# Experts in whole, cross output by tiles, router logits with tokens on partitions

## The chip, the cores and the metric

One core of a Trainium2 chip runs the kernel, in float32. The metric is the device time of one execution in microseconds (us). The kernel before took 1678.66 us, the median of three runs (1677.26 to 1680.45). TensorE (PE) multiplies matrices; VectorE (DVE), ScalarE (ACT) and GpSimd (POOL) work element by element; SyncE (SP) issues the loads of weights. PSUM, where TensorE writes, has eight banks of 512 columns.

## The reference

Two residual networks one after the other on 256 tokens of width 1024. The change touches the second half of the first: memory cross attention and a mixture of experts.

```python
h = h + memory_cross_attention(rms_norm(h, cross_norm), mem_n, w_xq, w_xk, w_xv, w_xo)   # 4 heads of 128
h = h + hierarchical_moe(rms_norm(h, moe_norm), ...)

# hierarchical_moe: 4 groups of 4 experts, the best group, two experts in it
g_prob = softmax(hf @ w_rg + b_rg);  grp = argmax(g_prob);  p_grp = g_prob[grp]
e_logits = (hf @ w_re + b_re)[group grp]              # 4 numbers a token
top_p, top_i = top_k(softmax(e_logits), 2)
gate = p_grp * top_p / sum(top_p)
y[token] = sum over its two experts of gate * (silu(x @ w_gate[e]) * (x @ w_up[e])) @ w_down[e]
# w_gate, w_up: 16 x 1024 x 512;  w_down: 16 x 512 x 1024
```

Around it stand a first mixer (forgetting attention and gated linear attention), and behind it four gated feed-forward layers of width 2816, a differential and a neighborhood attention.

## The kernel before

**Products in split float32.** A float32 matrix product is made of three products of a shorter format: each operand is split in a high half (the value rounded, float32r) and a low half (the rest). `products` issues high x high, high x low and low x high. All weights come as 284 *chunks* of 128 x 2048 float32, 1 MB each, through a ring of 6 raw buffers and 3 split buffers. For each chunk n: SyncE loads it in two transfers of 512 KB once the chunk six before is split (line 460); ScalarE makes the high half once TensorE has used chunk n-3 (`hi`, L1345); VectorE makes columns 0 to 1279 of the low half (`lo`, L1739) and GpSimd columns 1280 to 2047 (`lo`, L2434), both once the high half is there. Every engine does its instructions in the order written, so a split waits behind whatever stands ahead of it on its engine. The order is written out by hand; semaphores tell one engine of another's work.

**Tokens.** The 256 tokens are two tiles of 128 (t = 0, 1). Activations stand with tokens on partitions; before a product TensorE *turns* (transposes) them, four blocks of 128 into one PSUM bank, ScalarE copies the high half to `x_hi` (`take_turn`, L1370) and VectorE the low half to `x_lo` (L1766).

**Cross output.** After the last unit of cross attention `out_projection("cross_out")` warms TensorE with 13 products of zeros, turns tile 0, does both its chunks, turns tile 1, does both its chunks. `residual` on VectorE adds the sum to `x` (L1962), multiplies by the gain of the next norm into `y` (L1970), and takes turns between. ScalarE squares `x` (L1364), GpSimd makes the inverse root (L2454, L2455).

**Router.** `small` (L1105 to 1107) computes the logits with the 20 router columns on partitions and both tiles' tokens on columns, VectorE copies them out (L2283), and `small_turn` turns them back to tokens on partitions (L1115). For each tile, one after the other, VectorE then takes the best group (L2295 to 2300), later the best two experts and their gates (L2321 to 2340). Each small step waits for the one before (`link`).

**Windows.** For each group a *window* of 128 slots holds the tokens that chose it: TensorE ranks the tokens (L845 to 849), VectorE builds 0/1 matrices `pick` (L2313), `gather` (L786) multiplies the gained tokens (`y_hi`, `y_lo`) by `pick` for two windows at a time in four quarters. ScalarE (L1534) and VectorE (L2029) split them into `window_x`. `pick` with `gates` gives the gate of each slot (L862); `pick` turned (L854) is for the way back. (A window of more than 128 tokens has a branch of its own, not taken here.)

**Experts' loop.** Each expert is cut in two groups of 256 hidden columns, 32 groups g. Chunks per group: two of gate and up (512 rows by 256 + 256 columns), one of down (256 rows by 1024 columns). TensorE's `step(g)`: first half of gate/up of g+1, turn of the hidden tile of g (L815), second half of gate/up of g+1, down of g (L826 to 828). Banks 0 and 1 take gate and up of even and odd groups. ScalarE: silu of g+1 (L1539), high half of the turned hidden tile (L1544); VectorE: gate times silu times up (L2040), low half (L2045). After a window's eight groups its sum is split (`slot_y`, L1563, L2062), multiplied by the turned `pick` (`scatter`, L797) and added to `x` (L2073). In the middle `gather` runs again for windows 2 and 3.

Of the kernel before, what the change touches and what calls it, by code (L numbers as in the profile page):

```python
# [115 lines left out]

CORES = ["fox", "cross", "diff", "na"]
# [53 lines left out]
def two_blocks(nc, a, out):  # L171
    with ExitStack() as ctx:
# [45 lines left out]
        junk = fb[:, 0:D]  # L218

# [51 lines left out]
        w_router_parts = [region_r(10832 + 160 * i, 160).rearrange("p (k c) -> p k c", k=KD) for i in range(2)]  # L271
        routerT = region(11152, S)[0:20, :]
# [179 lines left out]
        def _(sp):  # L452
# [18 lines left out]

            def swiglu(name):
# [39 lines left out]
            swiglu("moe")  # L512
# [17 lines left out]
        def _(pe):  # L530
# [50 lines left out]

            def projection(name, between=None, ready=None, behind={}):
# [34 lines left out]
            def out_projection(name, ready, by_halves=False):  # L617
                count = SUM_SRC[name][1]

                def piece(i, t):  # L620
# [5 lines left out]
                    for k in range(2):  # L626
                        for half in range(2):
# [4 lines left out]
                                            i == count - 1 and k == 1)  # L632
                    if t == 0 and i == count - 1:
# [37 lines left out]
                for i in range(count - 2):  # L671
                    for t in range(NT):
                        piece(i, t)
                for t in range(NT):
                    for i in (count - 2, count - 1):
                        piece(i, t)
# [89 lines left out]
            def experts():  # L766
# [3 lines left out]
                def gather(w, quarters):  # L770


                    for q in quarters:
                        if w == 0:
                            pe.wait_ge(pick_ready, NT * 2)
                            pe.wait_ge(gained_lo, 1)
# [24 lines left out]
                def gate_up_half(n, w, g, half, it=None):  # L801
                    weights(n, it)
                    if half == 0 and g % 16 == 0:
                        pe.wait_ge(gathered_lo, 4 * (w // 2) + 4)
                    for k in range(4):
                        c = slice(512 * k, 512 * k + 512)
                        xh, xl = window_x[w]
                        last = products(psum[:, g % 2, :], xh[:, 4 * half + k, :], xl[:, 4 * half + k, :], w_hi[:, n % SPLIT, c],
                                        w_lo[:, n % SPLIT, c], half == 0 and k == 0, half == 1 and k == 3)
                    last.then_inc(weights_used, 1)  # L810

                def turn_hidden(g, it=None):
                    pe.wait_ge(hid_done, shifted(NT * (g + 1), it, 2 * NT))
                    for f in range(2):
                        last = pe.transpose(psum[:, g % 2, f * P:f * P + P], hid[:, g % 2, 0, f * P:f * P + P], ident)  # L815
                    last.then_inc(hid_turned, 1)

                def down_sum(n, w, g, it=None):
                    weights(n, it)
                    pe.wait_ge(hid_lo, shifted(g + 1, it, 2))  # L820
                    for f in range(2):
                        for half in range(2):
                            c = slice(1024 * f + 512 * half, 1024 * f + 512 * half + 512)
                            bank = psum[:, 4 + 2 * (w % 2) + half, :]
                            hh, hl = (h[:, g % 2, f, 0:P] for h in (h_hi, h_lo))
                            pe.matmul(bank, hh, w_hi[:, n % SPLIT, c], start=False, stop=False, skip_group_check=True)  # L826
                            pe.matmul(bank, hh, w_lo[:, n % SPLIT, c], start=False, stop=False, skip_group_check=True)
                            last = pe.matmul(bank, hl, w_hi[:, n % SPLIT, c], start=False, stop=False, skip_group_check=True)
                    last.then_inc(weights_used, 1)

                def step(w, g, it=None, gathers=False):
                    n, w_next = base + 2 + 3 * g, (g + 1) // 8
                    gate_up_half(n, w_next, g + 1, 0, it)
                    if gathers:
                        gather(2, (0, 1))
                    turn_hidden(g, it)
                    gate_up_half(n + 1, w_next, g + 1, 1, it)
                    if gathers:
                        gather(2, (2, 3))
                    down_sum(n + 2, w, g, it)  # L840
# [9 lines left out]
                gather(0, range(4))  # L850
                pe.wait_ge(pick_ready, NT * WINDOWS)
                for w in range(WINDOWS):
                    for t in range(NT):
                        last = pe.transpose(psum[:, 6 + w // 2, (w % 2) * 256 + t * P:(w % 2) * 256 + t * P + P],  # L854
                                            pick[:, w, t, :].bitcast(F32), ident)
                last.then_inc(pick_turned, 1)
                gate_up_half(base, 0, 0, 0)
                gate_up_half(base + 1, 0, 0, 1)
# [5 lines left out]
                last.then_inc(slotv_done, 1)  # L864
                pe.wait_ge(slotv_out, 1)
# [1735 lines left out]
```

## Time and profile before

| What | Value |
|---|---|
| Profiled execution | 1678.64 us, span 1676.9 us from first to last instruction, mean granted TensorE clock 0.976 |
| TensorE (PE) busy | 1562.6 us, 93% |
| VectorE, ScalarE, GpSimd busy | 876.4, 801.9, 920.1 us |
| Chain that ended last, by engine | PE 69%; POOL 12%; DVE 7%; issue 7%; ACT 5% |
| its largest lines | L532, L534, L533 (TensorE products) 46%; L2434 (GpSimd split) 12% |
| GpSimd busy tenths, slices 1 to 16 of 40 | 4446 3227 9989 9945 |
| DMA busy tenths, the same slices | 9531 3227 9989 9946 |
| Loads of expert weights | 64 of gate, 64 of up, 64 of down, 512 KB each |

The span is cut in 40 slices of 41.9 us; the digits give the busy share in tenths, 9 for 90% or more. The chain of waits is followed back from the last instruction, at each step to what released it. "issue" is time in which the engine waited for nothing that the profile shows. Times in all rows below count from the span's start. A busy share says that an engine was occupied, not that it was the bound: idle time of an engine off the path costs nothing.

### The profile page before, as it was taken

To read this page: it belongs to the slowest core of one execution; us is meant where nothing else is said; L and a number is where in the kernel's file an instruction comes from. 1 tells how busy PE (TensorE), PEld (TensorE's weight loads), DVE (VectorE), ACT (ScalarE), POOL (GpSimd) and SP (SyncE) were. 2 spreads that over 40 slices of the span, in tenths; PEclk is the share of its full clock that TensorE was granted. 3 is DMA by queue.
4 is the path that set the end of the run, shared out by engine and by line. 5 is a ranking of instruction groups with operands and counts; after the bars stand their busy time and mean duration, and the time that the engine had idled before them with its cause. 6 is when DMAs were issued, how large, how long until landed. Compare 5 with 4: busy or idle time off the path is not lost.

```text
span 1676.9 us, 21421 instructions
## 1 busy us (share of the span) xinstructions
PE 1562.6 (93%) x7369; PEld 1250.0 (75%) x7369; DVE 876.4 (52%) x1077; ACT 801.9 (48%) x942; POOL 920.1 (55%) x416
## 2 busy tenths in 40 slices
PE   6898986999999979999898999998999999999998
PEld 5676764777777758888676688886888777878886
DVE  4564547777777753333556533335333475653333
ACT  4543333677666643444447444444343445453433
POOL 4446322799899945555433355554555443145553
PEclk9999997999999999999999999999999999999999
DMA  9531322799899946555451475554555454145550
GB/s 330 192 138 51 121 72 88 251 342 342 300 345 332 343 153 203 191 184 193 158 175 51 163 261 177 196 180 162 190 184 192 151 201 151 33 160 196 178 172 26
DMA packets 218849, 315.60 MB, mean 188 GB/s; under 512 B 14480, under 2 KB 170784, under 8 KB 218656
## 3 DMA queue, kind: packets, MB, share of 16 engines
q1 hardware_dynamic: 212832, 301.21, 53.0%
q10 hardware_dynamic: 5952, 13.52, 2.3%
q8 instruction: 41, 0.67, 0.2%
q14 instruction: 24, 0.20, 0.0%
HBM read 313.65 MB, written 1.05 MB: 188 GB/s over the span
## 4 chain that ended last, share of the span: by engine, by line
PE 69%; POOL 12%; DVE 7%; issue 7%; ACT 5%; DMA 1%; ACTq 0%; SPq 0%; POOLq 0%; DVEq 0%
PE psum L532 16%; PE psum L534 15%; PE psum L533 15%; POOL sb_w_lo L2434 12%; PE psum L716 5%; PE psum L718 5%; PE psum L717 5%; ACT sb_w_hi L1345 2%; ACT sb_fb L1364 2%; PE psum L1051 1%; PE psum L705 1%; DVE sb_w_lo L1739 1%; PE psum L973 1%; ACT sb_x_hi L1370 1%; DVE sb_x L1959 1%
## 5 line engine op out<-in xcount | busy, mean ns | idle before, releaser
L2434 POOL TENSOR_TENSOR sb_w_lo<-sb_raw,sb_w_hi 128x768 fp32r<-128x768 f32 x284 | 852.0, 3015 | 576.2 <-ACT sb_w_hi L1345 576.1
L1739 DVE TENSOR_TENSOR sb_w_lo<-sb_raw,sb_w_hi 128x1280 fp32r<-128x1280 f32 x284 | 498.2, 1755 | 389.6 <-ACT sb_w_hi L1345 389.1
L1345 ACT ACTIVATE sb_w_hi<-sb_raw 128x2048 fp32r<-128x2048 f32 x284 | 542.0, 1912 | 230.4 <-PE psum L718 114.8
L532 PE MATMUL psum<-sb_w_hi,sb_x_hi 128*128 128x512 f32 x1344 | 541.3, 403 | 34.0 <-DVE sb_x_lo L1766 19.6
L534 PE MATMUL psum<-sb_w_hi,sb_x_lo 128*128 128x512 f32 x1344 | 528.0, 393 | 0.0
L533 PE MATMUL psum<-sb_w_lo,sb_x_hi 128*128 128x512 f32 x1344 | 527.1, 392 | 0.0
L532 PEld LDWEIGHTS psum<-sb_w_hi,sb_x_hi 128*128 128x128 f32 x1344 | 254.6, 189 | 103.8 <-DVE sb_x_lo L1766 25.6
L534 PEld LDWEIGHTS psum<-sb_w_hi,sb_x_lo 128*128 128x128 f32 x1344 | 254.3, 189 | 55.3
L533 PEld LDWEIGHTS psum<-sb_w_lo,sb_x_hi 128*128 128x128 f32 x1344 | 255.3, 190 | 49.8
L716 PE MATMUL psum<-sb_w_hi,sb_h_r 128*128 128x512 f32 x352 | 137.6, 391 | 0.4
L718 PE MATMUL psum<-sb_w_hi,sb_h_r 128*128 128x512 f32 x352 | 137.0, 389 | 0.0
L717 PE MATMUL psum<-sb_w_lo,sb_h_r 128*128 128x512 f32 x352 | 137.0, 389 | 0.0
L1501 ACT ACTIVATE sb_h_r<-psum 128x512 fp32r<-128x512 f32 x44 | 26.3, 599 | 167.4 <-PE psum L705 167.4
L2000 DVE TENSOR_TENSOR sb_h_r<-psum,sb_h_r 128x512 fp32r<-128x512 f32 x44 | 30.4, 692 | 125.0 <-ACT sb_h_r L1501 125.0
L1495 ACT ACTIVATE sb_fb<-psum,sb_rstd 128x256 f32<-128x256 f32 x88 | 41.3, 474 | 104.3 <-PE psum L534 104.2
L1370 ACT ACTIVATE sb_x_hi<-psum 128x512 fp32r<-128x512 f32 x50 | 28.4, 597 | 124.5 <-PE psum L560 109.2
L2454 POOL TENSOR_SCALAR sb_vtmp<-sb_sums 128x1 f32<-128x1 f32 x34 | 8.3, 243 | 133.0 <-ACT sb_fb L1364 132.7
L716 PEld LDWEIGHTS psum<-sb_w_hi,sb_h_r 128*128 128x128 f32 x352 | 66.1, 188 | 15.5 <-issue 2.1
L1994 DVE SCALAR_TENSOR_TENSOR sb_fb<-psum,sb_rstd,sb_fb 128x256 f32<-128x256 f32 x88 | 41.9, 480 | 66.8 <-ACT sb_fb L1495 66.8
L718 PEld LDWEIGHTS psum<-sb_w_hi,sb_h_r 128*128 128x128 f32 x352 | 66.1, 188 | 13.8
L717 PEld LDWEIGHTS psum<-sb_w_lo,sb_h_r 128*128 128x128 f32 x352 | 66.1, 188 | 13.5
L1766 DVE TENSOR_TENSOR sb_x_lo<-psum,sb_x_hi 128x512 fp32r<-128x512 f32 x50 | 32.9, 685 | 49.4 <-ACT sb_x_hi L1370 49.0
(293 smaller groups left out, 1416.2 us busy)
## 6 DMA issues: line engine op xcount, KB each, us to landing
sb_raw<-ffn_wg SPq DMA_DIRECT2D x88, 512.0 KB, 3.7
sb_raw<-ffn_wu SPq DMA_DIRECT2D x88, 512.0 KB, 4.6
sb_raw<-ffn_wd SPq DMA_DIRECT2D x88, 512.0 KB, 4.1
sb_raw<-w_expert_gate SPq DMA_DIRECT2D x64, 512.0 KB, 3.7
sb_raw<-w_expert_up SPq DMA_DIRECT2D x64, 512.0 KB, 4.8
sb_raw<-w_expert_down SPq DMA_DIRECT2D x64, 512.0 KB, 4.2
sb_raw<-w_in SPq DMA_DIRECT2D x24, 512.0 KB, 11.4
sb_raw<-diff_w_in SPq DMA_DIRECT2D x24, 512.0 KB, 4.4
```

The lines of the kernel that those rows point to most:

```text
L532: pe.matmul(bank, xh, wh, start=first, stop=False)
L533: pe.matmul(bank, xh, wl, start=False, stop=False)
L534: return pe.matmul(bank, xl, wh, start=False, stop=last)
L716: pe.matmul(bank, hh, w_hi[:, n % SPLIT, c], start=False, stop=False, skip_group_check=True)
L717: pe.matmul(bank, hh, w_lo[:, n % SPLIT, c], start=False, stop=False, skip_group_check=True)
L718: last = pe.matmul(bank, hl, w_hi[:, n % SPLIT, c], start=False, stop=final and f == 1, skip_group_check=True)
L1345: act.activation(w_hi[:, n % SPLIT, :], raw[:, n % RAW, :], ACT.Copy).then_inc(hi_done, 1)
L1370: act.activation(x_hi[:, t, 4 * kk:4 * kk + 4, :], psum[:, turn_bank(name, i), :].rearrange("p (k c) -> p k c", k=4), ACT.Copy, scale=subl ...
L1495: act.activation(silu[:, par, t, :], psum[:, 2 * par + t, 0:GROUP], ACT.Silu, scale=rstd[:, NORM_AT[name], t:t + 1]).then_inc(silu_done, 1)
L1739: dve.tensor_tensor(w_lo[:, n % SPLIT, 0:LO_V], raw[:, n % RAW, 0:LO_V], w_hi[:, n % SPLIT, 0:LO_V].bitcast(F32), ALU.subtract).then_inc(l ...
L1994: dve.scalar_tensor_tensor(hid[:, par, t, :], psum[:, 2 * par + t, GROUP:2 * GROUP], scale, silu[:, par, t, :], ALU.mult, ALU.mult).then_i ...
L2434: pool.tensor_tensor(w_lo[:, n % SPLIT, LO_V:CHUNK], raw[:, n % RAW, LO_V:CHUNK], w_hi[:, n % SPLIT, LO_V:CHUNK].bitcast(F32), ALU.subtrac ...
```

## The change

- **Experts in whole.** The loop runs over 16 experts instead of 32 groups. Four chunks of gate and up (256 rows by 512 + 512 columns, so each transfer reads full rows of the weight matrix) and two of down. Gate goes to bank 0, up to bank 1, the turned hidden tile to bank 2, with one pair for all experts. TensorE's step: turn of expert e, four gate/up chunks of e+1, two down chunks of e. ScalarE's silu and VectorE's product are 512 wide and stand behind the high and low half of one more chunk. After a scatter TensorE waits for VectorE's first addition, as bank 2 is then free for the turn.
- **Split of the experts' chunks** between VectorE and GpSimd: 1408 and 640 columns instead of 1280 and 768, for the 96 chunks of the experts alone (`lo_cut`).
- **Cross output by tiles.** The turn of tile 0 moves into the attention, ahead of its last unit's product; tile 1's turn comes between tile 0's two chunks; the turns of the next norm's input go between and into tile 1's chunks. The warming products go.
- **Router.** The logits come with tokens on partitions: 128 tokens of `x` are the stationary side, 40 columns (high and low half of the 20 router columns) the moving side. No copy out and no turning back. The products of a tile's halves follow its turns. The steps of the routing on VectorE take both tiles in one operation. The split of the gained tokens (`y_hi`, `y_lo`) goes ahead of the routing, tile by tile.
- **Order around it.** `pick` is turned after the gates' product; three of expert 0's gate/up chunks go ahead of both. Chunk splits move to fit.

```diff
+def lo_cut(n):
+    return LO_V + 128 if START["moe"] <= n < START["ffn1_0"] else LO_V
...
+                    return [(i, w[e].rearrange("e (k p) c -> p (e k) c", p=P)[:, 2 * c:2 * c + 2, :], 2)
+                            for i, w in enumerate((gate, up))]
...
+                if name == "cross_out":
+                    pe.wait_ge(turn_lo, TURN_BASE["cross_y"] + 1)
+                    piece(0, 0)
+                    turn_at("cross_y", 1)
+                    piece(1, 0)
+                    pe.wait_ge(turn_lo, TURN_BASE["cross_y"] + 2)
+                    piece(0, 1)
+                    turn_at("moe", 0)
+                    piece(1, 1, lambda: turn_at("moe", 1))
+                    return
...
                 def step(w, e, it=None, gathers=False):     # TensorE
+                    n, w_next = base + 4 + 6 * e, (e + 1) // 4
+                    turn_hidden(e, it)
+                    gate_up(n, w_next, e + 1, 0, it)
+                    gate_up(n + 1, w_next, e + 1, 1, it)
                     if gathers:
+                        pe.wait_ge(hid_lo, 2 * (e + 1))
                         gather(2, (0, 1))
+                    gate_up(n + 2, w_next, e + 1, 2, it)
                     if gathers:
                         gather(2, (2, 3))
+                    gate_up(n + 3, w_next, e + 1, 3, it)
+                    down_sum(n + 4, w, e, it)
...
                 gather(0, range(4))
+                for c in range(3):
+                    gate_up(base + c, 0, 0, c)
...
                     if w:
                         scatter(w - 1)
+                        pe.wait_ge(scatter_taken, NT * (w - 1) + 1)
...
+            def route_logits(t, half):
+                pe.wait_ge(turn_lo, TURN_BASE["moe"] + 2 * t + half + 1)
+                for k in range(4 * half, 4 * half + 4):
+                    pe.matmul(psum[:, 4, 64 * t:64 * t + 40], x_hi[:, t, k, :], w_router_both[:, k, :],
+                              start=k == 0, stop=False, skip_group_check=True)
+                    last = pe.matmul(psum[:, 4, 64 * t:64 * t + 20], x_lo[:, t, k, :], w_router_both[:, k, 0:20],
+                                     start=False, stop=k == KD - 1, skip_group_check=True)
...
                 def step(e, it=None, gathers=False):        # ScalarE
+                    n = base + 4 + 6 * e
                     hi(n + 2, it)
+                    take_hidden(e, it)
+                    hi(n + 3, it)
+                    hi(n + 4, it)
...
+                    hi(n + 6, it)
+                    gated(n, (e + 1) // 4, e + 1, it)
+                    hi(n + 7, it)
...
+            split_through(START["moe"])                      # ScalarE, after cross attention
+            for t in range(NT):
+                take_turn("moe", 2 * t)
+                take_turn("moe", 2 * t + 1)
+                act.wait_ge(resid_done, NT + t + 1)
+                square("moe", t, x[:, t, :])
+                act.activation(y_hi[:, t, :], y[:, t, :], ACT.Copy).then_inc(gained_hi, 1)
+                if t == 0:
+                    split_through(START["moe"] + 1)
...
                 def step(e, it=None, gathers=False):        # VectorE
+                    lo(n + 6, it)
+                    hidden((e + 1) // 4, e + 1, it)
+                    lo(n + 7, it)
...
-            for t in range(NT):                              # VectorE, routing: per tile before
-                v = rt[:, t, :]
-                link(dve.tensor_copy(g8[:, 0:4], v[:, 0:4]))
-                link(dve.max(top, g8))
...
+            dve.tensor_tensor(hot, spread(iota4.unsqueeze(1), [4]), spread(both(68, 69), [4]), ALU.is_equal).then_inc(hot_ready, 1)
+            split_through(START["moe"] + 1)
...
+            link(dve.tensor_tensor(by_group, both(4, 20).rearrange("p t (g e) -> p t g e", g=4),
+                                   spread(hot.unsqueeze(3), [4, 4]), ALU.mult))
...
-                pool.tensor_tensor(w_lo[:, n % SPLIT, LO_V:CHUNK], raw[:, n % RAW, LO_V:CHUNK], ...
+                pool.tensor_tensor(w_lo[:, n % SPLIT, lo_cut(n):CHUNK], raw[:, n % RAW, lo_cut(n):CHUNK], ...
```

## Rows read from the trace of the kernel before

**Rows 1.** Chain of waits in order of time: start us, us, what.

```profile
321.41 2.63 POOL sb_w_lo L2434
...
428.62 2.30 POOL sb_w_lo L2434
```

**Rows 2.** Groups by line, 320 to 430 us (last: whole span): busy, mean ns | idle.

```profile
L2434 POOL TENSOR_TENSOR sb_w_lo<-sb_raw,sb_w_hi 128x768 fp32r<-128x768 f32 x37 | 113.4, 3103 | 0.0
...
L1345 ACT ACTIVATE sb_w_hi<-sb_raw 128x2048 fp32r<-128x2048 f32 x37 | 70.8, 1913 | 10.0 <-PE psum L828 10.0
...
L2476 POOL TENSOR_TENSOR sb_y<-sb_y,sb_arena 128x512 f32<-128x512 f32 x2 | 2.5, 1272 | 0.2
```

**Rows 3.** Order of time, TensorE: start us, us, engine, line, what, count.

```profile
367.07 0.39 PE L534 MATMUL psum<-sb_w_hi,sb_x_lo 128*128 128x512 f32 x1
...
367.55 0.47 PE L532 MATMUL psum<-sb_w_hi,sb_x_hi 128*128 128x512 f32 x1
...
368.32 0.39 PE L532 MATMUL psum<-sb_w_hi,sb_x_hi 128*128 128x512 f32 x1
...
370.14 0.39 PE L534 MATMUL psum<-sb_w_hi,sb_x_lo 128*128 128x512 f32 x1
```

**Rows 4.** Order of time, VectorE and GpSimd, 253 to 275 us.

```profile
253.57 1.82 POOL L2434 TENSOR_TENSOR sb_w_lo<-sb_raw,sb_w_hi 128x768 fp32r<-128x768 f32 x1 [0.86 <-ACT sb_w_hi L1345]
253.90 2.04 DVE L1970 TENSOR_TENSOR sb_y<-sb_x,sb_gain 128x512 f32<-128x512 f32 x1
...
258.57 0.69 DVE L1970 TENSOR_TENSOR sb_y<-sb_x,sb_gain 128x512 f32<-128x512 f32 x1
...
267.10 1.49 DVE L1739 TENSOR_TENSOR sb_w_lo<-sb_raw,sb_w_hi 128x1280 fp32r<-128x1280 f32 x1 [3.38 <-ACT sb_w_hi L1345]
267.14 3.11 POOL L2434 TENSOR_TENSOR sb_w_lo<-sb_raw,sb_w_hi 128x768 fp32r<-128x768 f32 x1 [0.89 <-ACT sb_w_hi L1345]
...
272.66 2.29 DVE L2303 TENSOR_TENSOR sb_arena_r<-sb_y,sb_arena_r 128x2048 fp32r<-128x2048 f32 x1
```

**Rows 5.** Order of time, TensorE, from cross attention to the experts.

```profile
237.30 1.67 PE L566 MATMUL psum<-sb_zeros 128*128 128x512 bf16 x7
...
240.83 0.50 PE L532 MATMUL psum<-sb_w_hi,sb_x_hi 128*128 128x512 f32 x1
...
261.24 1.11 PE L560 MATMUL psum<-sb_const,sb_y 128*128 128x128 f32 x4 [0.81 <-DVE sb_y L1970]
...
268.99 0.30 PE L1115 MATMUL psum<-sb_const,sb_arena 20*128 20x20 f32 x2 [0.51 <-DVE sb_arena L2283]
...
277.04 5.96 PE L786 MATMUL psum<-sb_arena_r 128*128 128x256 f32 x32 [2.06 <-DVE sb_arena_r L2313]
...
284.63 0.47 PE L532 MATMUL psum<-sb_w_hi,sb_x_hi 128*128 128x512 f32 x1 [0.76 <-DVE sb_x_lo L2029]
...
294.87 3.54 PE L862 MATMUL psum<-sb_gates,sb_arena_r 128*128 128x17 f32 x16 [4.54 <-DVEq L2341]
...
306.34 0.39 PE L826 MATMUL psum<-sb_w_hi,sb_h_r 128*128 128x512 f32 x1
```

**Rows 6.** Order of time, VectorE: where the routing of the first tile begins.

```profile
284.40 0.22 DVE L2321 TENSOR_SCALAR sb_arena<-sb_arena 128x4 f32<-128x4 f32 x1
```

**Rows 7.** Order of time: VectorE's additions after a scatter; TensorE's last expert product.

```profile
429.93 2.34 DVE L2073 TENSOR_TENSOR sb_x<-sb_x,psum 128x1024 f32<-128x1024 f32 x2
...
596.83 0.39 PE L828 MATMUL psum<-sb_w_hi,sb_h_r 128*128 128x512 f32 x1
```

**Rows 8.** Stretches: length, busy time and count of five engines, PEclk, DMA share, GB/s.

```profile
360.00:380.00 20.00, 19.66 (x85) 14.64 (x84) 14.71 (x12) 14.63 (x13) 20.00 (x8) 1.00 1.00 340
...
36.00:44.00 8.00, 8.00 (x37) 6.38 (x36) 2.94 (x6) 1.92 (x1) 3.61 (x2) 1.00 1.05 386
```

**Rows 9.** Order of time: silu and hidden product of one group, in the experts' loop.

```profile
379.83 0.48 ACT L1539 ACTIVATE sb_fb<-psum,sb_arena 128x256 f32<-128x256 f32 x1 [0.62 <-PE psum L534]
...
380.94 0.47 DVE L2040 SCALAR_TENSOR_TENSOR sb_fb<-psum,sb_arena,sb_fb 128x256 f32<-128x256 f32 x1
```

More of the change, by code:

```diff
@@ L470, in out_projection, with experts, gate_up_rows @@
                     load(START[name] + i, full_rows(w, 2 * OUT_ORDER.get(name, range(count))[i]))
+            def experts():
+                n = START["moe"]
+                gate, up = (a[w][0] for w in ("w_expert_gate", "w_expert_up"))
+                def gate_up_rows(e, c):
+                    return [(i, w[e].rearrange("e (k p) c -> p (e k) c", p=P)[:, 2 * c:2 * c + 2, :], 2)
+                            for i, w in enumerate((gate, up))]
+                for c in range(4):
+                    load(n + c, gate_up_rows(slice(0, 1), c))
+                with sp.Fori(0, 15) as it:
+                    for c in range(4):
+                        load(n + 4 + c, gate_up_rows(bass.ds(it + 1, 1), c), it)
+                    for g in range(2):
+                        load(n + 8 + g, down("moe", g, it), it)
+                for g in range(2):
+                    load(n + 94 + g, down("moe", 30 + g, None))
             def swiglu(name):
@@ L511, in _ @@
             out_projection("cross_out")
[L512 removed]
+            experts()
             swiglu("ffn1_0")
@@ L632, in piece @@
                                             i == count - 1 and k == 1)
+                        if k == 0 and between is not None:
+                            between()
                     if t == 0 and i == count - 1:
@@ L799, in scatter, with gate_up @@
                         last.then_inc(scattered, 1)
-                def gate_up_half(n, w, g, half, it=None):
+                def gate_up(n, w, e, c, it=None):
                     weights(n, it)
[L803 to L809, printed above, removed]
-                    last.then_inc(weights_used, 1)
@@ L812, in turn_hidden @@
[L812 to L829, printed above, removed]
@@ L1098, in attention @@
                         turn_one({"fox": "mix_y", "na": "na_y"}[name], n - len(units) + 2)
+                    if name == "cross" and n == len(units) - 1:
+                        turn_at("cross_y", 0)
                 apply(len(units) - 1)
@@ L2284, in _ @@
-            dve.wait_ge(logits_done, 4)
-            dve.wait_ge(rstd_ready, NT * (NORM_AT["moe"] + 1))
+            split_through(START["moe"])
+            i = NORM_AT["moe"]
+            dve.wait_ge(gain_landed[i % 2], 16 * (i // 2 + 1))
+            dve.wait_ge(turned, TURN_BASE["moe"])
+            for t in range(NT):
+                if t == 0:
+                    dve.wait_ge(sum_t0, SUM_AT["cross_out"] + 1)
+                else:
+                    dve.wait_ge(weights_used, START["moe"])
+                for half in range(2):
+                    c = slice(512 * half, 512 * half + 512)
+                    added = dve.tensor_tensor(x[:, t, c], x[:, t, c], psum[:, 4 + 2 * t + half, :], ALU.add)
+                    if half == 0:
+                        link(added)
+                    else:
+                        resid[0] += 1
+                        added.then_inc(resid_done, 1)
+                        dve.wait_ge(resid_done, resid[0])
+                    dve.tensor_tensor(y[:, t, c], x[:, t, c], gain[:, i % 2, c], ALU.mult).then_inc(turn_src, 1)
+                take_turn("moe", 2 * t)
+                take_turn("moe", 2 * t + 1)
@@ new lines, in _, with best @@
+            link(last)
+            dve.sem_inc(logits_out, 1)
+            link(dve.tensor_copy(both(24, 28), both(0, 4)))
+            def best(c0):
+                for t in range(NT):
+                    last = dve.max(rt[:, t, 40:48], rt[:, t, c0:c0 + 8])
+                link(last)
+                for t in range(NT):
+                    last = dve.max_index(rt[:, t, 48:56].bitcast(U32), rt[:, t, 40:48], rt[:, t, c0:c0 + 8])
+                link(last)
+            best(24)
+            dve.tensor_scalar(both(64, 65), both(40, 41), -1.0, None, ALU.mult).then_inc(route_in, 1)
```

302 lines of the change are left out of this document (160 added, 142 removed).

## The prediction

> **What bounds the kernel now.** I read the page first. Its chain of waits ends mostly on TensorE everywhere, except in one stretch: from about 302 to 582 us, the experts, it runs through GpSimd's low-half splits (line L2434) one after the other. There its splits follow each other every (428.62 - 321.41) / 35 = 3.06 us [rows 1]. Then I read that stretch by lines. GpSimd is never idle: 37 splits in 110 us, none waiting, 3.10 us each by the record; ScalarE's high halves take 1.91 of every 3.06 us and wait for TensorE [rows 2], so ScalarE has room. TensorE is nearly full, but not the bound: its 512-column products follow each other by (370.14 - 368.32) / 8 = 0.2275 us [rows 3], so a chunk of 12 costs 2.73 us, and a turn of a hidden tile (two transposes) adds 367.55 - 367.07 - 0.23 = 0.25 us [rows 3]. Three chunks and a turn: 8.44 us of TensorE against 3 x 3.06 = 9.18 us of GpSimd.
>
> Why 3.06 us? The two subtractions that split a chunk, VectorE's 1280 columns and GpSimd's 768, each read two SBUF tensors and hold each other up. GpSimd alone takes 1.82 us; started beside VectorE's it takes 3.11, and VectorE's is not lengthened (1.49). Where GpSimd started first, a VectorE product of 0.69 us took 2.04 [rows 4]. So they take turns: per chunk about 3.11 - 1.82 = 1.3 us for VectorE's turn, and the rest of 3.06, about 1.75, for GpSimd's. That sum, not either engine, is the limit.
>
> Before the experts lies a thin stretch: from the end of cross attention to the experts' steady state TensorE mostly waits for small vector work. I read its order of time on each engine for the marks below.
>
> **The change part by part.** All sums are against the profiled execution: span 1676.9, time 1678.6 us, practically the median of the three runs (1678.66).
>
> *The split of the experts' chunks, 1408/640 columns.* VectorE: 2048 columns took 2.29 us and 1280 took 1.49 [rows 4], so 1.04 ns a column; 128 more cost 0.13. GpSimd: 768 took 1.82 [rows 4], 512 took 1.27 [rows 2], so 2.1 ns a column; 128 fewer save 0.27. If they take turns, a chunk goes from 3.06 to 3.06 + 0.13 - 0.27 = 2.92 us. If GpSimd's record alone scaled (3.06 x 640 / 768), it would be 2.55, and TensorE would set the pace at 2.82. Below nothing would be a loss of 0.13, if only VectorE's turn grew. I take 2.92, since the rows show the blocking. The Trainium skill (SBUF — State Buffer, "Who interferes with whom") calls this pair of ports an exclusive lock: whoever starts first has it for the whole instruction and the other waits. By that rule moving columns pays only the difference of the two rates (2.92), by plain scaling of the record 2.55; the 3.11, 1.82 and 2.04 us above side with the lock.
>
> *Experts in whole.* Products, transposes, loads and splits keep their number: six chunks an expert instead of twice three. ScalarE's and VectorE's small operations are halved in count at double width. Their engines are not the bound, so I count nothing for that. The gate and up weights now come as full rows of 512 columns instead of 256, so a piece of memory is 2 KB instead of 1 KB.
>
> The loop's time: after the first four gate/up chunks there are 92 chunks left in both kernels. Before, the fourth is done at 306.34 and the last at 596.83 + 0.39 = 597.2 [rows 5, 7]: 290.9 us. At 3.06 the 92 chunks are 281.5, and 9.4 us are stretches where TensorE did something else (scatter, gather, the tail). TensorE's own floor: 92 x 2.73 = 251.2, turns 31 x 0.25 = 7.8, three scatters of 8 products, 5.5, and, estimated, 3.6 for the gather (32 products of half the width) and 4 for clearing banks and the tail: 272. After: 92 x 2.92 + 9.4 = 278. Two new waits are added. After a scatter TensorE waits for VectorE's first addition (bank 2 now belongs to the turn): scatter's first half 0.9, addition 2.34 / 2 = 1.2 [rows 7], behind a split, so 0.5 to 1.5 us, three times, say 3. Behind that wait stand the turn and the next expert's chunks. The turn of expert e now comes before the next expert's first chunk; its cover is below, and I put 0 to 5 us on it, 2 taken, in the sum. Part of the 3 lies in the 9.4 already and in slack (272 against 278), so I take 1: 279 to 280, a gain of about 11 us. Bounds: 0 (loop stays at 3.06) and 18 (TensorE's floor).
>
> *From cross attention to the fourth chunk.* Marks before, and where I expect them, each by its own chain with the durations of before.
> First product of the cross output: 240.83. Today 13 warming products and a turn stand ahead of it from 237.30 [rows 5]. The turn of tile 0 goes ahead of the last score product and its split under it, so it starts at about 237.7: 3.1 us earlier. By tiles, tile 1's turn hides under tile 0's products.
> Logits: before, the last turn starts as the residual ends, at 261.24, then come 24 router matmuls and two turns back, done at 268.99 + 0.3 [rows 5]. After, VectorE has one split less ahead of tile 1's residual (1.5 us) and no GpSimd split against it (the 2.04 against 0.69 of [rows 4]: 1.3), so with the 3.1 from the start and about 1 from tile 1's products, which no turn interrupts, the residual ends near 254.5. The two tiles' logits are 32 small matmuls, of which only the last 8 (1 to 2 us) follow the last turn, and no turning back. But ScalarE's third turn stands behind a square and a copy of 1024 columns (each half of 1.91 [rows 2]) and a high half (1.91), of which some 2 us count. Logits at about 259.5: 9.5 us earlier.
> Gather: 277.04 [rows 5]. Between logits and gather there are today 7.8 us, with the 2.29 us low half of the gained input [rows 4] that moves ahead of the logits. Both tiles in one operation saves about 1.5. But a weight split of 1.6 is put there, half covered by the ranking. I take 266.5: 10.5 earlier.
> First expert product: 284.63 [rows 5], after 32 gather matmuls, 8 transposes and the wait for the last quarter. After, transposes stand later and the first chunk needs two quarters: 272.4, 12.2 earlier.
> Routing: VectorE spent 284.40 to 294.8 on it [rows 6], tile by tile, some 2 x 21 instructions of 0.25 us, and TensorE waited 4.54 us for it [rows 5]. For both tiles at once it is 16 or so steps: 3.5 to 4 us, then a split of 1.6 that the third chunk waits for, so TensorE waits about 1.6.
> Fourth chunk: added is an open end at expert 0, whose turn now waits for ScalarE's and VectorE's hidden work with nothing beside it, some 2.5 us. Chunk by chunk (four of 2.73, gates' small matmuls and pick's transposes 2.7, the former alone 3.54 today [rows 5], waits 1.6 and 2.5) this gives about 291.5, against 306.34 + 0.25: 15 us earlier. Bounds: 6 (only the cross start and one of the later savings survive, as when TensorE is at its lower clock for longer) and 19 (no wait at all).
>
> Sum: 15 + 11 = 26, less 2 for the turn's cover: 24 us. 1678.6 - 24 = 1654.6.
>
> **The rivals.**
> *Loads are the bound behind the lock.* In the loop the DMA engines are busy all the time (share 1.00) at 340 GB/s, and a chunk of 1.05 MB every 3.06 us is just that [rows 8]. If this is a ceiling, the loop gains nothing: 1678.6 - 15 = 1664. For it: the share. Against: 386 GB/s with pieces of 2 KB in the opening [rows 8], which is what gate and up become, and GpSimd never waited for a load. 2.92 us a chunk needs 359 GB/s. The Trainium skill (HBM Reference, "Specifications") gives a core about 358 GB/s when its pair shares the memory and some 425 alone; by the first a chunk would take 2.93. The 386 shows that this run is not held at the first.
> *The turn is no longer covered: slower.* Before, the silu starts as soon as its last product is out (379.83) and the hidden product is done at 381.4 [rows 9], 1.7 us after it, with 5.5 us of chunks to cover it. After, a high half (1.91) stands ahead of the silu and a split ahead of the hidden product, and both are double width (0.47 becomes 0.75): 0.1 + 1.9 + up to 1.5 for the port + 1.5 + 0.75 = 4.5 to 5.7 us, against two down chunks, 5.5. If the split comes later than this, every expert pays. The change turns slower when the uncovered part passes 24 / 15 = 1.6 us for each of 15 experts; with 2.3 us it costs 35 and gives 1690. For it: the margin falls from 3.8 us to nearly none, and there is no second pair of banks. Against: the chain has no other member, and at 2.92 the port has less queue than at 3.06.
> *The front part gives back most.* If TensorE's clock stays low through gather and the first chunks, or ScalarE's queue holds up tile 1, 6 us remain there: 1678.6 - 6 - 9 = 1664.
>
> **How the numbers follow.** Forecast as summed, 1646 to 1662: 0.70. Loads or port keep 3.06 (1664): 0.13. Front part mostly lost (1664): 0.11. Uncovered turn (1690): 0.04. Something unnamed that leaves it within 0.2% or slower: 0.02. 0.2% is 3.4 us, about what can be told from no change. Faster 0.94, same 0.02, slower 0.04. Low end: the loop at TensorE's floor, 15 + 18 = 33, so 1645; high end 1668, which takes in both weaker cases with 4 us to spare.
>
> **What would show it.** After: GpSimd's split about 2.9 us apart or with gaps filled by TensorE; VectorE's near 1.62 us where unblocked; chunks of TensorE back to back with waits under 0.3 us at the turns; load rate about 355 GB/s. First cross output product at 237.7, gather near 266.5, fourth chunk near 291.5, last chunk near 571. Wrong if GpSimd stays at 3.06 without a gap, if a turn waits over a microsecond for VectorE's hidden product in the loop, or if loads land after ScalarE wants them.

## The result, and the profile after

The changed kernel took 1650.09 us (median of 4 runs, 1648.62 to 1652.63) against 1677.96 us (median of 4, 1675.65 to 1680.45): a ratio of 0.9837 with a 95% interval of 0.982 to 0.9854, so 24 to 30 us less. The forecast was 1654.6, a gain of 24.0.

First the page of the changed kernel: part 4, the chain that ended last, and two rows of part 5.

```profile
PE 82%; DVE 7%; ACT 5%; issue 3%; POOL 2%; DMA 1%; ACTq 0%; SPq 0%; DVEq 0%; POOLq 0%
...
L2539 POOL TENSOR_TENSOR sb_w_lo<-sb_raw,sb_w_hi 128x768 fp32r<-128x768 f32 (+1 forms) x284 | 838.0, 2965 | 571.3 <-ACT sb_w_hi L1410 571.1
L1811 DVE TENSOR_TENSOR sb_w_lo<-sb_raw,sb_w_hi 128x1280 fp32r<-128x1280 f32 (+1 forms) x284 | 502.6, 1771 | 381.7 <-ACT sb_w_hi L1410 380.8
```

GpSimd's share of the chain fell from 12% to 2%. Its split is L2539 now, VectorE's L1811, ScalarE's high half L1410. TensorE's products are L558 to L560, the turn of the hidden tile L859, the down products L873 to L875.

Next, order of time on TensorE from cross attention to the loop (start us, us, engine, line, what, count, the wait ahead of it). These answer to [rows 5].

```profile
233.87 1.16 PE L1104 MATMUL psum<-sb_hidden,sb_arena 128*128 128x128 f32 x8
235.16 0.50 PE L558 MATMUL psum<-sb_w_hi,sb_x_hi 128*128 128x512 f32 x1
...
263.45 6.01 PE L826 MATMUL psum<-sb_arena_r 128*128 128x256 f32 x32 [1.69 <-DVE sb_arena_r L2421]
269.30 0.40 PE L558 MATMUL psum<-sb_w_hi,sb_x_hi 128*128 128x512 f32 x1
...
275.83 0.50 PE L558 MATMUL psum<-sb_w_hi,sb_x_hi 128*128 128x512 f32 x1 [0.90 <-DVE sb_w_lo L1811]
...
287.62 0.66 PE L859 MATMUL psum<-sb_const,sb_fb 128*128 128x128 f32 x4 [2.94 <-DVE sb_fb L2111]
288.03 0.52 PE L558 MATMUL psum<-sb_w_hi,sb_x_hi 128*128 128x512 f32 x1
288.34 0.63 PE L559 MATMUL psum<-sb_w_lo,sb_x_hi 128*128 128x512 f32 x1
288.77 0.63 PE L560 MATMUL psum<-sb_w_hi,sb_x_lo 128*128 128x512 f32 x1
```

The first row is the last unit of cross attention. It stands 2.4 us earlier than its counterpart of before (236.31), and nothing of the change lies ahead of it but one turn. The reason is TensorE's clock in a stretch ahead of the change. One row of the windows view for the kernel before, then one for the kernel after (us, busy time and count of PE, PEld, DVE, ACT and POOL, granted clock, DMA share, GB/s):

```profile
224.00:228.00 4.00, 3.17 (x9) 2.28 (x8) 1.28 (x2) 0.27 (x1) 0.00 (x0) 0.50 0.88 296
```

```profile
224.00:228.00 4.00, 3.08 (x14) 2.45 (x15) 2.40 (x4) 1.50 (x7) 0.00 (x0) 1.00 0.91 321
```

A granted clock of 0.50 is the lower of the two levels, 1.2 GHz. In the runs below, which share the code up to there with or without the change, it was anything from 0.50 to 1.00 in this stretch, and the last unit came between 231.06 and 236.79 us: the low stretches move from run to run, so this is chance and no gain. I therefore count all marks from that last unit (236.31 and 233.87).

| Mark, us after attention's last unit | before | after | moved | forecast |
|---|---|---|---|---|
| first product of the cross output | 4.5 | 1.3 | -3.2 | -3.1 |
| logits done (turned back, before) | 33.0 | 21.5 | -11.5 | -9.5 |
| gather | 40.7 | 29.6 | -11.2 | -10.5 |
| first expert product | 48.3 | 35.4 | -12.9 | -12.2 |
| fourth chunk done (after: and expert 0's turn) | 70.0 | 54.2 | -15.9 | -15 |
| last chunk of the experts done | 360.9 | 337.4 | -23.6 | -24 |
| first product of the next layer | 375.3 | 352.0 | -23.4 | |

So 23.4 us come from where the change is. Of the 27.2 by which the two profiled spans differ (1676.9 and 1649.7), 2.4 lie ahead of it and 1.4 behind it, in code that it leaves alone.

The steady loop: windows view of the kernel after, and GpSimd's group by line in the same stretch (busy, mean ns | idle). They answer to [rows 8] and [rows 2].

```profile
300.00:340.00 40.00, 39.99 (x174) 30.87 (x173) 31.68 (x19) 28.86 (x20) 40.00 (x15) 1.00 1.01 362
...
L2539 POOL TENSOR_TENSOR sb_w_lo<-sb_raw,sb_w_hi 128x640 fp32r<-128x640 f32 x15 | 43.8, 2957 | 0.0
```

GpSimd is never idle, and it is still the pace. Two successive copies of a turned hidden tile on ScalarE give the time of an expert, 326.07 - 308.51 = 17.56 us, or 2.93 us a chunk:

```profile
308.51 0.58 ACT L1608 ACTIVATE sb_h_r<-psum 128x512 fp32r<-128x512 f32 x1
326.07 0.58 ACT L1608 ACTIVATE sb_h_r<-psum 128x512 fp32r<-128x512 f32 x1
```

PE shows 39.99 of 40 us busy here and yet isn't the bound: a record lasts 0.39 us where products follow each other by 0.23, so a product that starts 0.39 us after the one before, as at 318.32 us, leaves no gap. The count beside the busy time tells it, 174 products here against 181 in a run below that isn't held up.

### The profile page after: what moved, and what is told of

Read it like the earlier page. It is cut to its first block, busy times and chain, and to the rows that moved or that the text cites. A ratio compares the mean times of both kernels' runs of the same rounds, so it can differ in the third digit from the quotient of the medians.

```text
span 1649.7 us, 21113 instructions
## 1 busy us (share of the span) xinstructions
PE 1546.0 (94%) x7347; PEld 1244.3 (75%) x7362; DVE 869.3 (53%) x1016; ACT 798.0 (48%) x910; POOL 907.8 (55%) x416
## 4 chain that ended last, share of the span: by engine, by line
PE 82%; DVE 7%; ACT 5%; issue 3%; POOL 2%; DMA 1%; ACTq 0%; SPq 0%; DVEq 0%; POOLq 0%
PE psum L558 18%; PE psum L560 18%; PE psum L559 18%; PE psum L756 5%; PE psum L758 5%; PE psum L757 5%; ACT sb_w_hi L1410 2%; PE psum L873 2%; PE psum L875 2%; PE psum L874 2%; POOL sb_w_lo L2539 2%; ACT sb_fb L1429 1%; PE psum L1104 1%; PE psum L745 1%; PE psum L1026 1%
## 5 line engine op out<-in xcount | busy, mean ns | idle before, releaser
L2539 POOL TENSOR_TENSOR sb_w_lo<-sb_raw,sb_w_hi 128x768 fp32r<-128x768 f32 (+1 forms) x284 | 838.0, 2965 | 571.3 <-ACT sb_w_hi L1410 571.1
L1811 DVE TENSOR_TENSOR sb_w_lo<-sb_raw,sb_w_hi 128x1280 fp32r<-128x1280 f32 (+1 forms) x284 | 502.6, 1771 | 381.7 <-ACT sb_w_hi L1410 380.8
L1410 ACT ACTIVATE sb_w_hi<-sb_raw 128x2048 fp32r<-128x2048 f32 x284 | 542.6, 1914 | 285.0 <-PE psum L560 143.9
L558 PE MATMUL psum<-sb_w_hi,sb_x_hi 128*128 128x512 f32 x1344 | 538.7, 401 | 32.0 <-DVE sb_x_lo L1838 18.2
L560 PE MATMUL psum<-sb_w_hi,sb_x_lo 128*128 128x512 f32 x1344 | 527.1, 392 | 0.0
L558 PEld LDWEIGHTS psum<-sb_w_hi,sb_x_hi 128*128 128x128 f32 x1344 | 254.3, 189 | 98.5 <-DVE sb_x_lo L1838 23.7
L560 PEld LDWEIGHTS psum<-sb_w_hi,sb_x_lo 128*128 128x128 f32 x1344 | 254.3, 189 | 55.1
## 6 DMA issues: line engine op xcount, KB each, us to landing
sb_raw<-w_in SPq DMA_DIRECT2D x24, 512.0 KB, 11.5
```

The lines of the kernel that those rows point to most:

```text
L558: pe.matmul(bank, xh, wh, start=first, stop=False)
L560: return pe.matmul(bank, xl, wh, start=False, stop=last)
L1410: act.activation(w_hi[:, n % SPLIT, :], raw[:, n % RAW, :], ACT.Copy).then_inc(hi_done, 1)
L1811: dve.tensor_tensor(w_lo[:, n % SPLIT, 0:lo_cut(n)], raw[:, n % RAW, 0:lo_cut(n)], w_hi[:, n % SPLIT, 0:lo_cut(n)].bitcast(F32), ALU.subtr ...
L2539: pool.tensor_tensor(w_lo[:, n % SPLIT, lo_cut(n):CHUNK], raw[:, n % RAW, lo_cut(n):CHUNK], w_hi[:, n % SPLIT, lo_cut(n):CHUNK].bitcast(F3 ...
```

## Experiments

"Loop" is the time from the end of the fourth chunk (for experts in whole, of expert 0's turn) to the end of the last down chunk, 92 chunks. It was 290.9 us before and 283.2 after. The ten runs below stand beside medians of 1676.8 to 1677.0 us for the kernel before.

### The split alone, and the split varied

First, the kernel before with `lo_cut` alone:

```diff
+def lo_cut(n):
+    return LO_V + 128 if START["moe"] <= n < START["ffn1_0"] else LO_V
```

> The kernel before with one part of the change, the split of the experts' chunks at 1408/640 columns. Turns at the port: a chunk of the loop costs 3.06 + 0.13 - 0.27 = 2.92 us, so 92 chunks give 9 to 13 us, 1665 to 1669 us. Loads as ceiling (pieces of 1 KB, 340 GB/s, 3.06 us a chunk): no gain, 1678, GpSimd with gaps. GpSimd's record scaling with its columns (2.55): TensorE's pace, 2.82, 18 us, 1660.

Measured: 1666.91 us, ratio 0.9943 (0.993 to 0.9957), 10.0 us less. Loop 304.15 to 584.19: 280.0, down 10.9. The loads still came in pieces of 1 KB, at 358 GB/s from 340 to 380 us. So neither loads nor experts in whole are needed for the loop's gain, and GpSimd's record doesn't simply scale with its columns.

Second, the kernel after with the split put back (`LO_V` for all chunks):

> The kernel after with the experts' split put back to 1280/768. Turns at the port: 17.5 us an expert becomes 18.4, the run 10 to 13 us longer, 1660 to 1663. If experts in whole, with their 2 KB pieces, had brought the loop's gain: no change, 1650.

Measured: 1662.89 us, 12.8 more than the kernel after. Loop 293.1. An expert took 18.4 us, the 6 x 3.06 of before. So with the old split experts in whole make the loop 2.2 us longer than before (293.1 against 290.9). The 14.0 us by which this run still beats the kernel before lie in the front (15.3 us less up to expert 0's turn). How much of that needs experts in whole, and how much is the order around them, no run separates.

Third, further the same way (`LO_V + 256`, 1536/512):

> The kernel after with the split at 1536/512. Turns at the port: 2.92 - 0.14 = 2.78 us a chunk, 16.7 us an expert, level with TensorE (6 x 2.73 + 0.25 = 16.6): 8 to 12 us shorter, 1638 to 1642. Loads as ceiling at the 355 to 362 GB/s that the loop after moved: no gain, 1650, GpSimd with gaps and ScalarE waiting for loads.

Measured: 1646.60 us, loop 275.5. In the loop it is nearly as expected, 7.7 us less than after, with an expert in 16.9 us. The run gained only 3.5, where 8 to 12 were expected: its profile gives 4 us back behind the experts (1067.9 us from the next layer's first product to the end, 1063.9 in the kernel after), in code that is the same. Its row of the same window:

```profile
300.00:340.00 40.00, 40.00 (x181) 32.76 (x180) 29.30 (x20) 30.12 (x20) 39.65 (x15) 1.00 1.02 373
```

373 GB/s at a DMA share of 1.02: a share of 1.00 at 340 GB/s [rows 8] was no ceiling.

Fourth, all but 16 columns on VectorE (`CHUNK - 16`):

> The kernel after with the experts' low halves all but whole on VectorE, 2032/16 columns. Turns at the port: VectorE's 2.28 and GpSimd's small one some 0.2, with the two hidden operations 0.24 a chunk: 2.7 us a chunk, so TensorE's pace, 16.6 to 16.8 us an expert, 1637 to 1641; nobody needs GpSimd. If two engines at work side by side were what makes the split fast: VectorE alone would be later than the two, and the run slower than 1650. Loads as ceiling: 1650.

Measured: 1646.31 us, where 1637 to 1641 were expected; loop 276.7, an expert in 16.8 us. With GpSimd all but left out the loop is within 1.2 us of 1536/512, and 6.5 faster than with 640 columns on it. Order of time of both engines in this run, GpSimd first:

```profile
321.12 2.31 POOL L2539 TENSOR_TENSOR sb_w_lo<-sb_raw,sb_w_hi 128x16 fp32r<-128x16 f32 x1 [0.41 <-ACT sb_w_hi L1410]
323.85 0.22 POOL L2539 TENSOR_TENSOR sb_w_lo<-sb_raw,sb_w_hi 128x16 fp32r<-128x16 f32 x1 [0.42 <-ACT sb_w_hi L1410]
...
321.08 2.28 DVE L1811 TENSOR_TENSOR sb_w_lo<-sb_raw,sb_w_hi 128x2032 fp32r<-128x2032 f32 x1 [0.44 <-ACT sb_w_hi L1410]
323.27 0.75 DVE L2111 SCALAR_TENSOR_TENSOR sb_fb<-psum,sb_arena,sb_fb 128x512 f32<-128x512 f32 x1
323.93 2.27 DVE L1811 TENSOR_TENSOR sb_w_lo<-sb_raw,sb_w_hi 128x2032 fp32r<-128x2032 f32 x1
```

Sixteen columns take GpSimd 2.31 us when VectorE's split of 2.28 started 0.04 ahead of it, and 0.22 when it is first (VectorE's split of that chunk starts at 323.93, as the hidden product keeps it busy). That is the turn-taking itself, with the size of the waiting instruction out of the way.

### The front, two parts undone

The first turn of the cross output put back behind the attention:

```diff
-                    if name == "cross" and n == len(units) - 1:
-                        turn_at("cross_y", 0)
...
+                    keep_warm(turn_bank("cross_y", 0), 7)
+                    turn_at("cross_y", 0)
+                    keep_warm(turn_bank("cross_y", 3), 6)
                     pe.wait_ge(turn_lo, TURN_BASE["cross_y"] + 1)
```

> The kernel after with the cross output's first turn back behind the attention, warmed by 13 products of zeros as before. By the prediction's sum the first cross output product comes 3.1 to 3.2 us later and all marks behind it as much: 1653. Rival: the chain to the logits runs through VectorE's residual and hides a part, 0 to 1.5 us.

Measured: 1662.55 us (1657.96 to 1667.62), 12.5 more, where 3 were expected. (The profile is of the execution of 1667.62.) In its place the edit costs what was expected: counted from attention's last unit, the first cross output product moves from 1.3 to 4.5 us, the first expert product from 35.4 to 39.2, the next layer's first product from 352.0 to 355.5. The rest lies behind: 1074.3 us from there to the end, against 1063.9. The windows view of this run around one change of layer, and (second fence) around the same change in the kernel after, which comes earlier. The windows aren't cut alike; from the products of zeros there (1317.09 and 1306.47 us) to the next layer's third chunk (1340.95 and 1328.09) it is 23.9 us here and 21.6 in the kernel after:

```profile
1315.00:1350.00 35.00, 28.85 (x118) 21.63 (x119) 23.72 (x21) 14.48 (x16) 12.70 (x12) 0.90 0.38 126
```

```profile
1305.00:1335.00 30.00, 24.58 (x114) 18.43 (x114) 22.58 (x20) 13.26 (x16) 12.69 (x11) 1.00 0.42 134
```

Nothing of the edit is there. That TensorE's clock was lower in later layers is shown (mean of the whole execution 0.972, in the kernel after 0.981); why it was so in this kernel more than in others stays open.

The routing's steps tile by tile again, as for the first of them:

```diff
-            best(24)
-            dve.tensor_scalar(both(64, 65), both(40, 41), -1.0, None, ALU.mult).then_inc(route_in, 1)
+            for t in range(NT):
+                link(dve.tensor_copy(one(t, 24, 28), one(t, 0, 4)))
+                best(t, 24)
+                ins = dve.tensor_scalar(one(t, 64, 65), one(t, 40, 41), -1.0, None, ALU.mult)
```

> The kernel after with the routing's steps taken tile by tile again, all else kept. Some 4 small operations more of 0.2 to 0.3 us ahead of the ranking and some 13 more of 0.2 behind the gather: gather 1 to 1.5 us later, third chunk of expert 0 another 2.5 to 3 later, run +3.5 to +4.5 us, 1654. Rival: the second half lies beside the two chunks that need no routing, and only the first counts: +1.2.

Measured: 1658.98 us, 8.9 more. The gather is 1.1 later, as expected. Behind it TensorE's wait for the third chunk grows from 0.90 to 5.96 us, twice what was expected, and the products after that wait run at half clock for a while. At the next layer the kernel is 7.5 us late. VectorE's and GpSimd's order of time says why the second half cost double:

```profile
279.19 0.16 DVE L2446 RECIPROCAL sb_arena<-sb_arena 128x1 f32<-128x1 f32 x1
279.39 1.48 DVE L2447 TENSOR_TENSOR sb_arena<-sb_arena,sb_rstd 128x1 f32<-128x1 f32 x1
280.90 0.16 DVE L2448 TENSOR_TENSOR sb_arena<-sb_arena 128x1 f32<-128x1 f32 x1
281.09 0.17 DVE L2449 TENSOR_TENSOR sb_arena<-sb_arena 128x8 f32<-128x8 f32 x1
281.29 1.38 DVE L2450 TENSOR_TENSOR sb_arena<-sb_arena 128x4 f32<-128x4 f32 x1
...
279.30 1.54 POOL L2548 TENSOR_TENSOR sb_w_lo<-sb_raw,sb_w_hi 128x640 fp32r<-128x640 f32 x1 [17.89 <-ACT sb_w_hi L1410]
281.10 1.55 POOL L2548 TENSOR_TENSOR sb_w_lo<-sb_raw,sb_w_hi 128x640 fp32r<-128x640 f32 x1 [0.26 <-ACT sb_w_hi L1410]
```

A product of one column, 0.16 us otherwise, takes 1.48 because GpSimd's split started 0.09 us before it. The longer chain of small steps runs into two splits that the short one is done before: 1.48 + 1.38 - 2 x 0.16 = 2.5 of the 5 us.

### The cover of the turn

VectorE's hidden product one split later:

```diff
                     lo(n + 6, it)
-                    hidden((e + 1) // 4, e + 1, it)
                     lo(n + 7, it)
+                    hidden((e + 1) // 4, e + 1, it)
```

> The kernel after with VectorE's hidden product put one split later, behind the low half of the expert's last chunk. In the loop after, the product is done 0.8 us ahead of TensorE's turn. A split of 1.6 to 2.2 us ahead of it uncovers the turn by 0.8 to 1.4 us or more; GpSimd's slack of 0.65 us an expert can't take it, as the chunks behind the turn stop too. By the prediction's rival: 15 x 1.1 to 2.2 = 17 to 33 us slower, 1667 to 1683. If the turn had cover from elsewhere: 1650.

Measured: 1690.02 us, ratio to before 1.0083 (1.0069 to 1.0097): slower than before by 13 us, and by 40 against the kernel after, more than expected; the loop took 321.1 us instead of 283.2. TensorE's waits in the loop (us in total, times, longest us), then its window:

```profile
PE psum L859 <- DVE sb_fb L2111: 20.3, 11, 2.0
...
300.00:340.00 40.00, 35.95 (x152) 28.08 (x151) 26.03 (x16) 24.93 (x17) 34.64 (x13) 0.96 0.89 314
```

Eleven waits, 1.85 us each on average, are half of it. Behind seven of them some eight products follow each other by 0.43 us instead of 0.23, the lower clock; behind the other four (three of 1.54 us, one of 2.00) none does. That is another 7 x 8 x 0.2 = 11 us, an estimate from these rows (0.96 granted on average in the window, 1.00 in the kernel after), which the expectation left out. In the kernel after the product ends at 304.90 + 0.74 = 305.64 and the turn starts at 306.49: 0.85 us of cover, as thin as the prediction said.

```profile
304.90 0.74 DVE L2111 SCALAR_TENSOR_TENSOR sb_fb<-psum,sb_arena,sb_fb 128x512 f32<-128x512 f32 x1
```

### The open end of expert 0, and a faster version

```diff
+                gate_up(base + 3, 0, 0, 3)
                 for w in range(WINDOWS):
                     for t in range(NT):
                         last = pe.transpose(psum[:, 6 + w // 2, ...       # turn of pick
-                gate_up(base + 3, 0, 0, 3)
...
                 split_through(base + 4)                                    # ScalarE
-                act.wait_ge(pick_turned, 1)
-                act.activation(pickT...
+                act.activation(rt[:, 0, 80:81], iota4[:, 0:1], ACT.Silu)   # loads the table early
                 split_through(base + 5)
                 act.wait_ge(slotv_out, 1)
                 gated(base, 0, 0)
+                act.wait_ge(pick_turned, 1)
+                act.activation(pickT...
```

> The kernel after with expert 0's open end filled: the eight transposes of pick go behind the fourth chunk, their copy behind the first silu, and the silu's table is loaded ahead of time by a one-element silu. TensorE's wait of 2.94 us at the first turn falls below 0.7, and the half clock of the nine products behind it (1.7 us) goes: -3 to -4.5 us, 1646. Rival: GpSimd's chain of splits starts no earlier, so the loop gives it back: 0.

Measured: 1649.56 us, no difference that can be told from the kernel after. In its place it works in part: the wait falls from 2.94 to 1.36 us, the products behind it run at full clock (0.23 us apart instead of 0.43), and from the first expert product to the next layer it takes 313.2 us instead of 316.5. The profile shows no stretch that gives those 3.3 back; by the marks the kernel's profiled run is 2.8 us earlier at the next layer and as long from there on (1063.9). The median doesn't confirm it. The wait that is left is for the hidden product on VectorE, with two chunks' splits ahead of it (282.21 to 286.74 us).

The four edits together: the split at 1536/512, the open end as above, and

```diff
-                    down_sum(n + 4, w, e, it)
+                    down_sum(n + 4, w, e, it, (lambda: turn_hidden(e + 1)) if e == 4 * WINDOWS - 2 else None)
...
                     hidden((e + 1) // 4, e + 1, it)                         # VectorE
+                    if e == 4 * WINDOWS - 2:
+                        take_hidden(e + 1)
                     lo(n + 7, it)
...
-            split_through(START["moe"] + 3 * MOE_GROUPS + 1)                # all three splitting engines
+            split_through(START["moe"] + 3 * MOE_GROUPS + 2)
             inverse_rms("final")
```

> The kernel after with four edits: the split at 1536/512; expert 0's open end filled as in the run before it; at the last expert the turn inside the last down chunk but one and its low half ahead of the last split; the third chunk of the next layer split ahead of the norms. Loop -7.5, open end -3.5, tail -1, TensorE's wait of 1.9 us for the next layer's third chunk -1.9: 1634 to 1639. Rival: with the open end filled the two first loop chunks still wait for GpSimd, 1641.

Measured: 1640.51 us (1636.37 to 1641.54), ratio 0.9778 (0.976 to 0.9796), 9.6 us less than the kernel after where 11 to 16 were expected. In its profile the part from attention's last unit to the next layer took 341.9 us instead of 352.0, and the layers behind 1061.4 instead of 1063.9.

Last, the same with 7 products of zeros behind the logits and 5 behind the ranking:

> The version with four edits, and 7 products of zeros behind the logits and 5 behind the ranking, where TensorE waits for VectorE 3.0 and 1.7 us. If the clock is what makes the first gather's 32 products take 6.0 to 6.4 us, against 2 x 2.1 in the loop, they now take about 4.2 to 4.5: -2 us, 1638. If those products are slow for another reason, no gain; if the zeros delay the ranking, +0.5.

Measured: 1638.56 us (1634.97 to 1640.43), ratio 0.9771 (0.9753 to 0.9788). Against the version without the zeros the medians can't tell a difference; the marks can: from the gather to the first expert product it is 5.0 us instead of 6.2, where the gather alone was expected to fall to 4.2 to 4.5.

```profile
257.34 1.51 PE L592 MATMUL psum<-sb_zeros 128*128 128x512 bf16 x5
259.23 5.13 PE L826 MATMUL psum<-sb_arena_r 128*128 128x256 f32 x32 [0.39 <-DVE sb_arena_r L2430]
```

It beats both kernels, by 38 and 11.5 us, and has the lowest median of all that ran here.

## Why the prediction was right, and where it was off

- **What bounds the loop.** Right, and shown by three runs: the split alone moves a chunk from 3.06 to 2.91 us, put back it is 3.06 again, and with VectorE doing nearly all of it GpSimd isn't needed. The Trainium skill (SBUF — State Buffer, "Who interferes with whom") calls it a lock held for a whole instruction; 16 columns in 2.31 us beside a split of 2.28, and in 0.22 when first, agree with it.
- **The split's size.** 2.92 us a chunk was forecast and came (17.56 / 6 = 2.93 with the turn). The bound of 2.55 from scaling the record is refuted by the split alone, 10 us and not 18.
- **The loop's sum.** It gained 7.7 us where 9 were summed (11 less 2): the mechanism was right, a term was mis-sized. The split alone brought 10.9 where 92 x 0.14 = 12.9 stood in the sum. Its chunks came at 2.91 us where 2.92 were forecast, but the 9.4 us in which the loop doesn't go at the pace of GpSimd's splits, carried over unchanged, grew to 280.0 - 92 x 2.91 = 12.3. GpSimd's waits in the loop show as much, for the kernel before and with the split alone (us in total, times, longest us). The prediction's mark of 571 for the last chunk lacks the 2 us of the sum; counted from attention's last unit it came at 573.7.

```profile
POOL sb_w_lo L2434 <- ACT sb_w_hi L1345: 12.7, 5, 4.6
```

```profile
POOL sb_w_lo L2439 <- ACT sb_w_hi L1350: 15.5, 8, 5.2
```

- **Experts in whole.** I counted nothing for them in the loop, 2 us for the turn's cover and 1 for the scatters. They cost 2.2 us with the old split and 3.2 with the new one (283.2 against 280.0), so the 3 were about right, but not where I put them. The turn has cover and waits not at all inside a window. TensorE's waits from 300 to 572 us (us in total, times, longest us), and its wait for the last expert's hidden tile in the kernel before (order of time):

```profile
PE psum L859 <- DVE sb_x L2146: 1.9, 3, 0.6
PE psum L873 <- DVE sb_h_r L2116: 1.6, 1, 1.6
```

```profile
594.22 0.47 PE L826 MATMUL psum<-sb_w_hi,sb_h_r 128*128 128x512 f32 x1 [1.70 <-DVE sb_h_r L2045]
```

  The first row is the scatter's addition, three times 0.63 where I summed 1 net. The second, the last expert's hidden tile, is nothing new: the kernel before waits 1.70 us for it too. To the scatters comes a term that the sum lacked, nine products at half clock behind the open end of expert 0, 9 x 0.2 = 1.8 us.
- **The front.** 15.9 (16.1 by the prediction's count, which adds 0.25 for a turn to the mark before) instead of 15, each mark within 1 us but the logits, which came 2.0 us earlier than forecast. The gather then gave 1.3 back: VectorE waited 0.77 us for GpSimd's inverse root, which stood behind a split and was itself held up by VectorE's low halves (1.40 us for a step that takes 0.56 otherwise), and a copy took 0.44 instead of 0.17 us. Undoing two edits prices them: 3.2 us for the early turn, 7.5 for routing both tiles at once, for which 3.5 to 4.5 had been expected. Some 2.5 of it are GpSimd's splits in the way of small steps, which I hadn't seen as a price of the routing; the half clock behind the longer wait is another 1.8. What the logits' new form and the other moves of order bring, some 5 us of the 15.9, no run prices by itself.
- **Third chunk's wait and expert 0's open end.** 0.90 us instead of 1.6, and 2.94 instead of 2.5. In the latter VectorE waits 0.81 us for the silu, which stood behind the load of silu's table (below):

```profile
286.81 0.75 DVE L2111 SCALAR_TENSOR_TENSOR sb_fb<-psum,sb_arena,sb_fb 128x512 f32<-128x512 f32 x1 [0.81 <-ACT sb_fb L1604]
```

- **The rivals.** Loads as ceiling: refuted, 362 and 373 GB/s moved, and 358 with the old pieces of 1 KB. The uncovered turn didn't come, but its mechanism is real: with the hidden product one split later the turns waited and the kernel was slower than before. That it took just the 1690 us of the prediction is chance: 15 turns of 2.3 us stood there, and the run had shorter waits and the lower clock behind most of them, for which there was no term. The front part kept its gain.
- **Size.** The sum of 24.0 stands against 23.4 in place; that the median gained 27.9 is due, as far as the profiles show, to stretches that the change leaves alone. That part was chance and no merit of the sum.

## What to carry to other kernels

When two engines take turns for two-input work, as here, add their times for a unit of work instead of taking the longer; then give the work to the engine with the lower price per column until another engine sets the pace (here TensorE, at 1536/512; at 2032/16 nothing more came), and keep small two-input steps of a critical chain out of the time of the other's long ones. Before merging loop bodies, write down what covers each turn-around: here the turn had 0.85 us of cover, and one split moved ahead of the product turned a gain of 28 us into a loss of 13. Read an edit's gain at marks counted from a common event, since the spans of these runs differ by 2 to 4 us, and once by 10, in stretches that an edit doesn't touch.

## What the runs showed of the hardware that was not expected

- A small two-input instruction on VectorE pays the whole of GpSimd's: 1.48 us for one column.
- TensorE's clock fell after short waits too: to half behind the open end of 2.94 us, and, with the hidden product one split later, behind seven of eleven waits of 1.54 to 2.00 us. With the open end filled in part (1.36 us left) the products behind it ran at full clock.
- The load of silu's table showed 1.28 us, and the silu started 1.31 us after the split ahead of it had ended (order of time on ScalarE, kernel after):

```profile
282.44 1.91 ACT L1410 ACTIVATE sb_w_hi<-sb_raw 128x2048 fp32r<-128x2048 f32 x1
284.36 1.28 ACT L1604 ACT_TABLE_LOAD   x1
285.66 0.69 ACT L1604 ACTIVATE sb_fb<-psum,sb_arena 128x512 f32<-128x512 f32 x1
```

The Trainium skill (ScalarE: Activation LUTs, "What ACT_TABLE_LOAD costs") gives about 1.28 us for the load, with which the row agrees, and a total of about 2.66 with a drain, of which this row shows nothing: here the measured 1.31 us decides.
